# Order of loads at the start, x tiles loaded in place, and the last two tiles of a hybrid decoder layer

## The edit

Three places. (1) At the start, x5, x6, x7 and H0, H1, H2 are loaded by turns, and the second block's c columns are computed one tile (128 columns) at a time between the slices of h of the first block. (2) x for the output projection is loaded straight into its place `x_res` through SyncE's queue: ten tiles during the gate stage, two per round of m, seven after it. `SG` says which slot holds which tile, so that the first ten lie where the gate stage has no buffers. The four buffers `xin5` are gone. (3) At the end tile 14 is multiplied by g_final on GpSimd and scaled on ScalarE into a buffer of its own; the last tile goes in columns 512, 256, 256, its `w_ple` products ahead of its later gate columns, its last gate piece in a bank of the tile before.

```diff
+    SG = list(range(4, 13)) + [16, 13, 14, 15, 0, 1, 2, 3]
...
-    for t in range(5, 8):
-        x_load(t)
-    for i in range(4, 16):
+    for i in range(3):
+        wf_load(4 + i)
+        x_load(5 + i)
+    for i in range(7, 16):
         wf_load(i)
...
     n_step("a", 4)
     n_step("b", 4, "dve")
-    n_step("a", 5)
-    n_step("b", 5, "dve")
+    wf_cast(H + 0, "dve")
     n_c(4, 4)
-    g_c(0, 0)
-    g_c(1, 0)
-    n_c(5, 5)
-    n_step("a", 6)
-    n_step("b", 6, "dve")
-    g_c(2, 0)
-    g_c(3, 0)
-    n_step("a", 7)
-    n_step("b", 7, "dve")
     for g in range(4):
-        mmg("c", g, 1, 0, 256)
-    wf_cast(H + 0, "dve")
-    g_c(0, 1, 0, 256)
-    n_c(6, 4)
-    g_c(1, 1, 0, 256)
-    n_c(7, 5)
-    g_c(2, 1, 0, 256)
-    g_c(3, 1, 0, 256)
-    mmp("h", 0)
-    wf_cast(H + 1, "act")
-    mmp("h", 1)
-    wf_cast(H + 2, "dve")
-    for g in range(4):
-        mmg("c", g, 1, 256, 256)
-    mmp("h", 2)
-    wf_cast(H + 3, "act")
-    mmp("h", 3)
+        g_c(g, 0)
+    for j in range(4):
+        mmp("h", j)
+        if j < 3:
+            n_step("a", 5 + j)
+            n_step("b", 5 + j, "dve")
+        for g in range(4):
+            mmg("c", g, 1, 128 * j, 128)
+        for g in range(4):
+            g_c(g, 1, 128 * j, 128)
+        if j < 3:
+            wf_cast(H + j + 1, "dve")
+            n_c(5 + j, 4)
     for t in range(8, 16):
         Rh[t].inherit(*Rsg[H:H + 4])
-    for g in range(4):
-        g_c(g, 1, 256, 256)
...
+    def xr_load(t, gate=()):
+        em.dma("sp", x_res[:, SG[t], :], xtile(t), Dxr[t], reads=list(gate), writes=[Rx[t]])
...
     for m in range(2, 8):
+        if m >= 3:
+            xr_load(2 * m - 6, [Rm[m - 1][0]])
+            xr_load(2 * m - 5, [Rm[m - 1][3]])
         sl = s4_slots()
...
-        em.op("dve", "tensor_tensor", dict(out=x_res[:, t, :], in0=psum[:, b0:b0 + 2, :].rearrange("p a b -> p (a b)"),
-                                           in1=xin5[t % 4][:, :], op=ALU.add),
-              reads=[Rps[b0], Rps[b0 + 1], Rxin5[t % 4]], writes=[Rx[t]])
-        s5_x(t + 4)
+        em.op("dve", "tensor_tensor", dict(out=x_res[:, SG[t], :], in0=psum[:, b0:b0 + 2, :].rearrange("p a b -> p (a b)"),
+                                           in1=x_res[:, SG[t], :], op=ALU.add),
+              reads=[Rps[b0], Rps[b0 + 1]], writes=[Rx[t]])
...
     em.dma("sp", gfb[:, :], g_ffn.partition_broadcast(128), Dgfb, writes=[Rgfb])
-    for t in range(4):
-        s5_x(t)
+    for t in range(10, NT):
+        xr_load(t)
...
-    s7_mm(LAST, (0,))
-    s7_b(LAST, 0, 1)
+    PC = [slice(0, 512), slice(512, 768), slice(768, D)]
...
+    def pre_z(t):
+        i = t % 2
+        em.op("pool", "tensor_tensor", dict(out=zb[i][:, :], in0=x_res[:, SG[t], :], in1=gfin[:, :], op=ALU.mult),
+              reads=[Rx[t], Rgfin], writes=[Rzb[i]])
+
+    def fin_z(t):
+        i = t % 2
+        rs, Rr = s7rs[t]
+        em.op("act", "activation", dict(out=zb[i][:, :], in_=zb[i][:, :], func=AF.Copy, scale=rs), reads=[Rr], writes=[Rzb[i]])
+        em.dma("sp", ytile(t), zb[i][:, :], Dyo[t % 8], reads=[Rzb[i]], final=True)
+
+    last_mm(BG, *ga, PC[0])
+    for half in range(2):
+        last_mm(BP, *pa, slice(512 * half, 512 * half + 512))
+    last_mm(BG, *ga, PC[1])
+    pre_z(LAST - 2)
+    s7_b(LAST - 1)
+    last_mm2()
+    s7_c1(LAST - 2)
+    last_sig(0)
+    last_add(0)
+    fin_z(LAST - 2)
+    last_sig(1)
     s7_c1(LAST - 1)
-    s7_mm(LAST, (1,))
-    s7_b(LAST, 1, 2, lambda: last_sq(0))
-    last_sq(1)
+    last_sig(2)
+    last_add(1)
+    last_add(2)
+    last_sq(0, 0, 512, Rxl[0:1])
+    last_sq(1, 512, D, Rxl[1:])
     s7_c2(LAST - 1)
...
-    em.op("pool", "tensor_tensor", dict(out=rsl, in0=msl[0], in1=msl[1], op=ALU.add),
-          reads=Rml, writes=[Rrs])
-    rsqrt(rsl, rsl, [Rrs], Rrs)
+    for a_, b_, f_ in ((msl[0], epsc, ALU.add), (rsl, msl[1], ALU.add), (rsl, nhalf, ALU.pow)):
+        em.op("pool", "tensor_tensor", dict(out=rsl, in0=a_, in1=b_, op=f_),
+              reads=(Rml[0:1] if b_ is epsc else Rml[1:2] if b_ is msl[1] else []) + [Rexp], writes=[Rrs])
```

More of the change, by code:

```diff
@@ L304, in build_nc @@
     o = C0 + 17408
[L305 to L308, removed]
     xn5 = []
@@ L314, in build_nc @@
     gfb, o = sbt(C0, [128, D], F32)
-    for i in range(2):
-        t_, o = sbt(o, [128, D], F32)
-        xin5.append(t_)
     junk5, o = sbt(o, [128, D], BF16)
@@ L334, in build_nc @@
     wfo = []
+    WFO0 = o
     for i in range(2):
@@ L338, in build_nc @@
     wpg_sb, o = sbt(o, [128, 8, D], BF16)
+    zb = [sbt(WFO0 + 4096 * i, [128, D], F32)[0] for i in range(2)]
     assert o <= D0
@@ L1140, in build_nc @@
     em.dma("pool", wo_sb[:, :, :], w_o.rearrange("(k p) n -> p k n", p=128), Dwo, writes=[Rwo])
+    Dxr = [em.newsem("dxr%d" % i) for i in range(NT)]
+    def xr_load(t, gate=()):
+        em.dma("sp", x_res[:, SG[t], :], xtile(t), Dxr[t], reads=list(gate), writes=[Rx[t]])
+    for t in range(10):
+        Rx[t].inherit(*Rwp, *Ru, *Rv, *Rt, Rctm, Rctv, Rwgf, *Rxn1, *Rs4[14:])
     for m in range(2, 8):
+        if m >= 3:
+            xr_load(2 * m - 6, [Rm[m - 1][0]])
+            xr_load(2 * m - 5, [Rm[m - 1][3]])
         sl = s4_slots()
@@ L1145, in build_nc @@
         w_done(*sl)
-    Rxin5 = [Res() for _ in range(4)]; Dxin5 = [em.newsem("dxin5%d" % i) for i in range(4)]
     Rxn5 = [Res() for _ in range(4)]
@@ L1151, in build_nc @@
     allpo = [Rpo[k][tb] for k in range(4) for tb in range(5)]
-    for r_ in Rxin5[0:2] + Rxn5:
+    for r_ in Rxn5:
         r_.inherit(*allco)
-    for r_ in Rxin5[2:4] + [Rj5, Rgfb]:
+    for r_ in [Rj5, Rgfb]:
         r_.inherit(*allpo)
[L1156 to L1161, removed]
+    for t in range(10, NT):
+        Rx[t].inherit(*(Rs4 + Rwp + Ru + Rv + Rt + Rwf + [Rctm, Rctv, Rwgf] + Rxn1))
     def s5_a(t):
@@ L1180, in build_nc @@
             s5_a(k)
-            st5[k] = norm_stat(x_res[:, k, :], Rx[k], junk5, Rj5)
+            st5[k] = norm_stat(x_res[:, SG[k], :], Rx[k], junk5, Rj5)
         if k >= 1:
@@ L1185, in build_nc @@
             em.op("dve", "reciprocal", dict(out=rs, in_=ms), reads=[Rms], writes=[Rrs])
-            em.op("dve", "scalar_tensor_tensor", dict(out=xn5[t % 4][:, :], in0=x_res[:, t, :], scalar=rs, in1=gfb[:, :],
+            em.op("dve", "scalar_tensor_tensor", dict(out=xn5[t % 4][:, :], in0=x_res[:, SG[t], :], scalar=rs, in1=gfb[:, :],
                                                       op0=ALU.mult, op1=ALU.mult),
@@ L1193, in build_nc @@
         for tb in range(5):
-            Ract[fl][tb].inherit(*allpo, Rgfb, Rj5, *Rxin5[2:4])
+            Ract[fl][tb].inherit(*allpo, Rgfb, Rj5)
     Rsg6 = [Res(), Res()]; Rxn6 = [Res() for _ in range(4)]; Rj6 = Res()
     for r_ in Rsg6 + Rxn6 + [Rj6]:
-        r_.inherit(*allco, *Rxin5[0:2], *Rxn5)
+        r_.inherit(*allco, *Rxn5)
     Rwfo = [Res(), Res()]; Dwfo = [em.newsem("dwfoa"), em.newsem("dwfob")]
@@ L1261, in s6_out @@
               lambda k, half, wi=wi: wfo[wi][:, k, half * 512:(half + 1) * 512], [Rwfo[wi]], nf)
-        em.op("dve", "tensor_tensor", dict(out=x_res[:, t, :], in0=psum[:, b0:b0 + 2, :].rearrange("p a b -> p (a b)"),
-                                           in1=x_res[:, t, :], op=ALU.add),
+        em.op("dve", "tensor_tensor", dict(out=x_res[:, SG[t], :], in0=psum[:, b0:b0 + 2, :].rearrange("p a b -> p (a b)"),
+                                           in1=x_res[:, SG[t], :], op=ALU.add),
               reads=[Rps[b0], Rps[b0 + 1]], writes=[Rx[t]])
@@ L1277, in s6_norm_steps @@
                 if 0 <= k - 1 < NT:
-                    st6[k - 1] = norm_stat(x_res[:, k - 1, :], Rx[k - 1], junk6, Rj6)
+                    st6[k - 1] = norm_stat(x_res[:, SG[k - 1], :], Rx[k - 1], junk6, Rj6)
                 t = k - 2
@@ L1282, in s6_norm_steps @@
                     em.op("dve", "reciprocal", dict(out=rs, in_=ms), reads=[Rms], writes=[Rrs])
-                    em.op("pool", "tensor_tensor", dict(out=xn6[t % 4][:, :], in0=x_res[:, t, :], in1=rs.to_broadcast([128, D]), op=ALU.mult),
+                    em.op("pool", "tensor_tensor", dict(out=xn6[t % 4][:, :], in0=x_res[:, SG[t], :], in1=rs.to_broadcast([128, D]), op=ALU.mult),
                           reads=[Rx[t], Rrs], writes=[Rxn6[t % 4]])
@@ L1297, in build_nc @@
     c7 = statc[0]
-    statc[0] += 2 * NT + 3
+    statc[0] += 2 * NT + 4
     LAST = NT - 1
@@ L1333, in s7_b @@
         em.op("dve", "tensor_tensor",
-              dict(out=x_res[:, t, cs], in0=x_res[:, t, cs], in1=tt7[i][:, cs], op=ALU.add),
+              dict(out=x_res[:, SG[t], cs], in0=x_res[:, SG[t], cs], in1=tt7[i][:, cs], op=ALU.add),
               reads=[Rtt7[i][h] for h in rr], writes=[Rx[t]] if t != LAST else [Rxl[h0]])
@@ L1343, in s7_c1 @@
         Rms = Res(); Rrs = Res()
-        em.op("act", "activation", dict(out=junk[:, :], in_=x_res[:, t, :], func=AF.Square, scale=1.0 / 32.0, accum_out=ms),
```

(60 more changed lines are left out.)

## What the kernel has to compute

```
hn = rmsnorm(x, g_mix)
z = hn @ w_in                       # columns: u | b | c | h | gate_pool | gate_conv
pool_out = pool_branch(u)           # trailing means over 2/4/8/16 tokens, minus u
conv_out = b * conv3(c * h)         # depthwise, causal
merged = sigmoid(gp) * (pool_out @ w_pool_up) + sigmoid(gc) * (conv_out @ w_conv_out)
x = x + merged @ w_o
x = x + swiglu(rmsnorm(x, g_ffn) @ w_ffn_in) @ w_ffn_out
x = x + sigmoid(rmsnorm(x, g_ple) @ w_ple_gate) * (p @ w_ple)
y = rmsnorm(x, g_final)
```

## The kernel as it stood

| | before |
|---|---|
| median of 3 runs | 968.3 us (966.61 to 968.33) |
| profiled execution, its own time | 968.34 us |
| its span (slowest core; cores 956.9 to 966.8) | 966.8 us |
| PE busy | 938.6 us (97%) |
| DVE busy | 449.6 us (47%) |
| ACT busy | 271.6 us (28%) |
| POOL busy | 253.1 us (26%) |
| chain that ended last | PE 89%, DMA 5%, DVE 2%, issue 2% |

### Profiler output for the unedited kernel

One profiled execution on the slowest core, in us unless ns is written; L12 is line 12 of the kernel. 1 busy time (PEld: TensorE's weight loads), 2 busy tenths in 40 slices (PEclk: granted clock), 3 DMA queues, 4 the chain that ended last, 5 costly groups with the idle time before them and its releaser, 6 DMA issues.

```text
span 966.8 us, 14989 instructions; the slowest of 8 cores (956.9 to 966.8 us)
## 1 busy us (share of the span) xinstructions
PE 938.6 (97%) x4984; PEld 456.4 (47%) x4984; DVE 449.6 (47%) x558; ACT 271.6 (28%) x548; POOL 253.1 (26%) x294
## 2 busy tenths in 40 slices
PE   7799899999999999999999999999999999999995
PEld 5544345544445434444444444444444444444442
DVE  3479754422223248526318225521632362156787
ACT  4563634322222224310110110011011101156444
POOL 1046453443333421010100110010310350038333
PEclk9899999999999999999999999999999999999998
DMA  9925653076222499662142442062926520026433
GB/s 267 316 89 137 100 56 33 14 108 75 28 28 28 54 213 281 117 77 23 16 62 22 65 45 22 1 82 28 150 36 78 63 47 1 1 33 145 139 136 132
DMA packets 138891, 80.93 MB, mean 84 GB/s; under 512 B 118895, under 2 KB 121583, under 8 KB 138800
## 3 DMA queue, kind: packets, MB, share of 16 engines
q0 software_dynamic: 77312, 38.35, 29.2%
q1 hardware_dynamic: 61360, 41.36, 16.3%
q10 hardware_dynamic: 144, 0.26, 0.1%
HBM read 87.71 MB, written 9.50 MB: 101 GB/s over the span
## 4 chain that ended last, share of the span: by engine, by line
PE 89%; DMA 5%; DVE 2%; issue 2%; POOL 1%; ACT 1%; DVEq 0%; POOLq 0%; SPq 0%; ACTq 0%
PE psum L90 89%; DMA t<-xp 3%; DVE t L90 2%; ACT t L90 1%; DMA t<-w_pool_up 1%; POOL t L90 1%; POOL t L118 0%; DVEq L140 0%; DVEq L101 0%; POOLq L140 0%; SPq L118 0%; ACTq L101 0%; POOLq L101 0%; POOLq L117 0%; SPq L117 0%
## 5 line engine op out<-in xcount | busy, mean ns | idle before, releaser
L90 PE MATMUL psum<-t,t 128*128 128x512 bf16 (+2 forms) x4856 | 928.9, 354 | 15.8 <-DVE t L90 11.0
L90 PEld LDWEIGHTS psum<-t,t 128*128 128x128 bf16 x4856 | 446.8, 99 | 497.6 <-issue 24.5
L90 DVE TENSOR_TENSOR t<-psum,t 128x1024 f32<-128x1024 f32 (+5 forms) x375 | 315.5, 844 | 464.5 <-PE psum L90 421.4
L90 ACT ACTIVATE t<-psum 128x512 f32<-128x512 f32 (+6 forms) x288 | 149.9, 533 | 575.3 <-PE psum L90 572.4
L90 POOL TENSOR_TENSOR t<-t,t 128x1 f32<-128x1 f32 (+4 forms) x93 | 109.5, 1186 | 232.4 <-DVE t L90 176.4
L118 POOL DMA_DIRECT2D t<-w_ffn_in x44 | 38.8, 890 | 339.7 <-PE psum L90 339.5
L90 ACT ACTIVATE t<-t 128x1024 bf16<-128x1024 f32 (+6 forms) x160 | 97.4, 620 | 80.1 <-DVE t L90 60.8
L90 DVE SCALAR_TENSOR_TENSOR t<-t,t,t 128x512 f32<-128x512 f32 (+3 forms) x84 | 92.9, 1116 | 22.7 <-POOL t L90 9.9
L90 POOL TENSOR_TENSOR t<-t 128x526 f32<-128x526 f32 (+10 forms) x51 | 55.0, 1079 | 89.2 <-ACT t L90 84.1
L90 DVE TENSOR_TENSOR t<-t,t 128x1024 f32<-128x1024 f32 (+3 forms) x20 | 21.6, 1080 | 2.2 <-DVE t L90 0.3
L90 ACT ACTIVATE t<-t,t 128x512 f32<-128x512 f32 (+2 forms) x21 | 14.0, 680 | 25.2 <-DVE t L90 25.2
(11 more groups left out here) (15 smaller groups left out, 19.9 us busy)
## 6 DMA issues: line engine op xcount, KB each, us to landing
t<-w_ffn_in POOLq DMA_DIRECT2D x44, 256.0 KB, 5.4
t<-xp SPq DMA_DIRECT2D x16, 512.0 KB, 12.7
t<-w_in SPq DMA_DIRECT2D x16, 512.0 KB, 14.6
t<-xp POOLq DMA_DIRECT2D x16, 512.0 KB, 5.4
yp<-t SPq DMA_DIRECT2D x16, 512.0 KB, 2.7
t<-w_in POOLq DMA_DIRECT2D x16, 256.0 KB, 5.9
t<-w_ffn_out POOLq DMA_DIRECT2D x4, 1024.0 KB, 10.4
t<-w_o POOLq DMA_DIRECT2D x1, 2048.0 KB, 16.5
```

Of the source, the lines that this page charges most:

```text
L90: fn = (lambda eng, meth=meth, kw=kw: getattr(eng, meth)(**kw))
```

## Forecast, written ahead of the run

TensorE was taken to bound the kernel, so gains come only where it waits, runs at its lower clock, or has finished. 968.3 - 3.8 - 2 - 1.3 = 961.2 us, range 957.5 to 965.5.

## Measured

The edit saved 0.74% of the run time.

The changed kernel takes 960.75 us (median of 4 runs) against 968.3 us: a ratio of 0.9926, interval 0.9909 to 0.9943, so 0.57 to 0.91% faster. All times given here are medians of fast executions; in some others one die shows a lower granted clock and the time is longer (1015.02 us in one of the kernel before). The profiled execution took 961.36 us, its span 959.8 us on the slowest core, now core 1 (before 966.8 us on core 7). The median core of each die gained 5.4 and 5.3 us, the slowest 7.0.

What follows compares the result with a forecast made beforehand.

Steps and rivals of the forecast that it cites:

- The stall of 1.97 us and the low clock behind it: Start of the output projection: TensorE's 1.97 us stall and some 1.8 us at low clock both go, about 3.8 us.
- Its reason, that ten tiles now come early: Output projection: nine tiles and a tenth of x load during the gate stage, where TensorE doesn't wait for loads.
- The start, 2 us: Start of the program: loads by turns let the h and c work end near 46; 2 us of the possible 3.5.
- That the gain at the start reaches the end: Whole kernel: the terms for the start, the output projection and the tail were subtracted in full from 968.3 us.
- The tail, 1.3 us by an earlier last scaling: Tail: tile 14's scaling leaves VectorE, the last piece is 256 columns; last scaling starts near 960.7, not 962.00: 1.3 us.
- The stores: Tail: the stores behind the last scaling were taken to stay, with no gain from them.

## Afterwards

### Why the prediction was right in the sum and off in its terms

The forecast was 961.2 us, the measured time 960.75 us. Its three terms were 3.8 us for the start of the output projection, 2 us for the start of the program, 1.3 us for the tail. The main cause of the gain is that TensorE no longer waits for x at the start of the output projection: with that part alone the kernel took 963.9 us against 967.9. The rest is the earlier start of the program. That the sum came within 0.5 us is partly luck: the start gave more than its term and the tail nothing, and the two errors cancel.

- **The stall of 1.97 us and the low clock behind it, 3.8 us: right in size.** On the slowest core before the change the rows give 1.97 us of stall and 1.69 us of half clock behind it (605.11 us for a piece that took 603.42 on another core); both are gone.
- **Its reason, that ten tiles now come early, during the gate stage: not needed.** With all x loads put back behind the gate stage, but in SyncE's queue, the kernel took 964.7 us against 963.9 with early loads. What had made x late was its place in GpSimd's queue, behind three weight issues: it landed 10.0 us after its own issue. Put ahead of the weights in the same queue, it landed in 5.2 us, but then later transposes held up VectorE for up to 7.3 us at a time on the slowest core, TensorE stalled 5.43 and 4.15 us there, and the kernel took 971.7 us against 966.7. Moving x to the other queue avoided both.
- **The start, 2 us: too small.** The block of h and c was expected to end near 46 us after some 17 us of work, which would have given 3.5 us; costlier short matmuls, a shared bank and a low clock were to take 1.5 of them. On six of eight cores the block took 16.26 us, without a gap and at a granted clock of 1.00, and ended between 43.9 and 44.8 us, so nothing had to be taken off there. The same later group of matmuls (26.49 us long in both traces) begins at 61.74 us instead of 65.36 (medians of the cores): 3.6 us. On the slowest core 2.89 us were left after the wait for w_pool_up; its own block ran in part at half clock (0.50 between 30 and 32 us) and took 17.94 us instead of 16.26. A new wait of 1.52 us, for the cast of two U slices behind ScalarE's evictions, may keep it from being more; it wasn't tried without.
- **That the gain at the start reaches the end, as the sum has it: only because the other part is there.** With the new start alone the kernel took 965.6 us against 967.9, a gain not clear of noise: the same x loads then came later still against TensorE's work, and TensorE stalled on seven cores, by up to 3.29 us, where before it had stalled on four by at most 1.97. The median core's TensorE started a later group 3.2 us earlier and ended 0.3 us earlier. By the times of the whole kernel the two parts alone gave 4.0 and 2.3 us, and both together 7.5, or 6.1 with the old tail (960.6 against 966.7), so that the traces show this and the times don't.
- **The tail, 1.3 us by an earlier last scaling: wrong.** The scaling of the last tile starts 5.62 to 5.90 us after TensorE's end, where it was 5.76 to 5.78. With the old tail put back the changed kernel took 960.6 us. The step that failed was to take VectorE's 1.28 us as saved once GpSimd and ScalarE have the work. On four cores GpSimd's product of 2.35 us runs beside VectorE's scaling of the tile before, which then takes 3.24 us instead of 1.28. On the other four ScalarE waits 1.63 us for GpSimd's norm of tile 14, which comes behind the product, with the last tile's sigmoids behind it. Without the product the last scaling started 5.10 to 5.19 us after TensorE's end on six cores. And on the slowest core the sigmoid of the last 256 columns waits until 951.70 for ScalarE's square of tile 15, though TensorE had ended at 949.87.
- **The stores.** On the slowest core 0.61 us went after TensorE's end. That isn't the tail either: from the last scaling to the end of the span the kernel before took 4.8 us there (4.7 to 5.1 on all cores), but four other kernels with the old tail, one of them with x loaded as before, took 4.0 to 4.6 us, as the changed kernel does (4.0 to 4.4). What shortens it stays open.

GpSimd's length in that pair, on core 1 of the changed kernel (groups of GpSimd by form, 942 to 949.5 us: count, busy us, mean ns, idle before):

```profile
L90 POOL TENSOR_TENSOR t<-t,t 128x1024 f32<-128x1024 f32 x1 | 2.4, 2351 | 0.0
```

The Trainium skill, "SBUF — State Buffer", section "SBUF: two separate sides", states that a GpSimd operation that reads SBUF and a VectorE operation with two SBUF inputs take a shared port pair as an exclusive lock, for the whole instruction, whichever starts first. The trace agrees: the scaling grew by 1.96 us beside a product of 2.35 us. On cores 0, 3, 4 and 6 the scaling had started first (939.18 against 939.65 us on core 0) and took 1.27 us; there the product took 3.03 us.

### What to carry to other kernels

Where a load is late, look first at what stands before it in its queue, and at what its new place will stand before: the first x landed 10.0 us after its issue behind the weights, 5.2 ahead of them and 5.9 through another queue, and in one of these orders later transposes were slow and the kernel lost 5 us. A gain upstream of a late load can be given back at that load, here 2.8 of 3.2 us on the median core, so the two have to be changed together. Before moving work from VectorE to GpSimd, look at what runs beside it and what stands behind it there: here the 1.28 us saved on VectorE came back as a scaling of 3.24 us on four cores and as a wait of 1.63 us on the other four.

### What the runs showed that was not expected

- The stall belonged to some cores only: in the profiled execution before the change TensorE stalled 1.34 to 1.97 us on cores 1, 3, 5 and 7 and not at all on the others, and the kernel's time is that of the slowest. No rule on core numbers is shown: in another execution of the same kernel, of 970.52 us, cores 6 and 1 were the longest (969.0 and 966.3 us).
- A spell at the lower clock cost 1.4 to 1.7 us a time (846.22 against 844.53 us for the same work), and it doesn't follow the length of the wait alone: after the change a wait of 2.15 us on core 1 was followed by one, a wait of 2.55 us on core 3 was not (844.54 us). Which core gets one decides part of the spread between cores.
- Reordering eight DMA issues, and nothing else, made the kernel 0.5% slower (0.2 to 0.9%).
